# The head of a fused two-block kernel: x as the first transfer, ten weight slots, context in x's place, smaller pieces of h, other products without use

**Profile.** One profiled execution on the slowest core, in us unless ns is written; L12 is line 12 of the kernel. 1 busy time (PEld: TensorE's weight loads), 2 busy tenths in 40 slices (PEclk: granted clock), 3 DMA queues, 4 the chain that ended last, 5 costly groups with the idle time before them and its releaser, 6 DMA issues.

```text
span 2837.4 us, 50597 instructions
## 1 busy us (share of the span) xinstructions
PE 2744.3 (97%) x22181; PEld 2597.8 (92%) x22181; DVE 1808.4 (64%) x2227; ACT 1250.1 (44%) x1377; POOL 272.5 (10%) x330
## 2 busy tenths in 40 slices
PE   6899999999999999999999999999999999999998
PEld 4698878798988998989999999989999999999998
DVE  3368767688777545557556555696667765467753
ACT  5323444445443334444444436545444443344444
POOL 0022002120111000002122130003000000000000
PEclk8899999999999999999999999999999999999999
DMA  9866535574776554435545554450345555555554
GB/s 405 327 233 247 197 131 202 204 277 162 258 248 231 191 194 167 164 138 190 179 171 175 178 172 151 149 178 16 121 169 194 195 191 194 199 195 194 190 189 142
DMA packets 93180, 546.88 MB, mean 193 GB/s; under 512 B 12673, under 2 KB 12961, under 8 KB 48033
## 3 DMA queue, kind: packets, MB, share of 16 engines
q1 hardware_dynamic: 69552, 466.39, 46.1%
q0 software_dynamic: 20480, 67.13, 6.9%
q10 hardware_dynamic: 2928, 10.15, 0.9%
HBM read 541.51 MB, written 2.10 MB: 192 GB/s over the span
## 4 chain that ended last, share of the span: by engine, by line
PE 68%; DVE 6%; ACT 2%; issue 2%; DVEq 0%; ACTq 0%
PE bank L743 67%; DVE r L2199 2%; ACT r L1494 1%; DVE f L2759 1%; PE bank L811 1%; DVE f L2823 0%; DVE f L2820 0%; ACT f L1852 0%; DVE f L2238 0%; DVE f L2812 0%; ACT L1840 0%; DVE f L2571 0%; DVE f L2588 0%; DVE f L2581 0%; DVE f L2583 0%
## 5 line engine op out<-in xcount | busy, mean ns | idle before, releaser
L743 PE MATMUL bank<-r,r 128*128 128x256 f32 (+1 forms) x19596 | 2387.5, 284 | 31.6 <-DVE r L2199 13.8
L743 PEld LDWEIGHTS bank<-r,r 128*128 128x128 f32 x19596 | 2320.9, 189 | 86.8 <-DVE r L2199 19.1
L2199 DVE TENSOR_TENSOR r<-f,r 128x2048 fp32r<-128x2048 f32 (+2 forms) x447 | 962.0, 2153 | 678.6 <-ACT r L1494 676.4
L1494 ACT CAST r<-f 128x2048 fp32r<-128x2048 f32 (+2 forms) x447 | 792.3, 1774 | 842.4 <-PE bank L743 632.0
L743 PE MATMUL bank<-f,f 128*128 128x128 f32 (+9 forms) x2000 | 316.8, 366 | 33.5 <-ACT f L1529 7.4
L743 PEld LDWEIGHTS bank<-f,f 128*128 128x128 f32 (+2 forms) x2000 | 215.7, 175 | 90.9 <-issue 37.6
L2238 DVE SCALAR_TENSOR_TENSOR f<-f,f,f 128x512 f32<-128x512 f32 x240 | 179.8, 749 | 52.4 <-DMA f<-in_later 36.4
L3084 POOL DMA_DIRECT2D f<-in_later x256 | 137.8, 539 | 776.6 <-DVE f L2238 468.0
L2759 DVE SCALAR_TENSOR_TENSOR f<-f,f,f 128x255 f32<-128x255 f32 (+1 forms) x272 | 134.3, 496 | 8.8
L1511 ACT COPY f<-bank 128x512 f32<-128x512 f32 x149 | 83.9, 584 | 101.3 <-PE bank L743 94.7
L3093 POOL TENSOR_TENSOR f<-f,f 32x512 f32<-32x512 f32 x24 | 60.7, 2528 | 654.6 <-DVE f L2697 654.6
(11 more groups left out here) (238 smaller groups left out, 961.3 us busy)
## 6 DMA issues: line engine op xcount, KB each, us to landing
f<-in_units SPq DMA_DIRECT2D x346, 1024.0 KB, 4.8
f<-in_units SPq DMA_DIRECT2D x124, 768.0 KB, 4.3
f<-in_later POOLq DMA_DIRECT2D x256, 256.0 KB, 4.4
f<-in_units SPq DMA_DIRECT2D x8, 576.0 KB, 4.9
f<-in_x ACTq DMA_DIRECT2D x2, 1024.0 KB, 14.9
f<-in_ctx ACTq DMA_DIRECT2D x2, 1024.0 KB, 11.1
f<-in_x_turned ACTq DMA_DIRECT2D x1, 2048.0 KB, 13.3
out<-f SPq DMA_DIRECT2D x4, 256.0 KB, 4.2
```

The lines of the kernel that those rows point to most:

```text
L743: return e.matmul(o, lhsT, rhs, start=start, stop=stop, skip_group_check=True)
L1494: e.copy(unit_view(high[HIGH_OF[u]][1], u), unit_view(raw[RAW_OF[u]][0], u)).then_inc(*up("w_hi", ("hi", u)))
L2199: e.tensor_tensor(unit_view(raw[RAW_OF[u]][1], u), unit_view(raw[RAW_OF[u]][0], u), unit_view(high[HIGH_OF[u]][1], u).bitcast(F32), ALU.su ...
```

**Old kernel.**

| what | value |
|---|---|
| median of three runs | 2841.09 us (2839.34 to 2844.94) |
| profiled execution, its own time | 2839.53 us |
| its span in the profile | 2837.4 us |
| PE busy | 2744.3 us, 97% |
| DVE busy | 1808.4 us, 64% |
| ACT busy | 1250.1 us, 44% |
| rate of the transfers from 60 to 70 us | 427 GB/s, DMA share 1.01 |
| mean rate over the span | 193 GB/s |

**Task.**

```python
def modulation(cvec, ada_w, ada_b):
    m = jax.nn.silu(cvec) @ ada_w + ada_b
    return jnp.split(m, 3, axis=-1)

def modulate(x, shift, scale):
    return layer_norm(x) * (1.0 + scale) + shift
...
        sh_l, sc_l, g_l = [m[:, None, :] for m in modulation(c, ada_w[i], ada_b[i])]
        h_lat = modulate(x, sh_l, sc_l)
...
            sh_c, sc_c, g_c = modulation(c_ctx, ada_w[i], ada_b[i])
            h_ctx = modulate(xc, sh_c, sc_c)
...
    z = h @ w_in
    c_q, c_kv, k_pe, q_b, k_b, v_b, gate = jnp.split(z, splits, axis=-1)
```

**Change tried.** The two halves of x are issued by the weights' queue ahead of all weights, instead of by ScalarE behind the columns (a table of small vectors). The small constants of the start (identity, eps and the like) become the last 131 columns of that table, so their own transfer goes. The context is loaded into the tile of x once x is turned, and the tile that it had becomes two more weight slots: ten in the head. h is rounded, subtracted and waited for in pieces of two K-tiles (128 model columns each), not four. The turns of x stand earlier and evenly between the units of ada; ScalarE copies one block of ada and one high part earlier. One product without use each stands behind the second and third unit of every scale block but that of q = 1, and three ahead of c_q in place of four; their bank is another.

Of the diff, the packing of the constants into the columns is left out.

```diff
@@ -298,7 +299,7 @@
 IN_HEAD = len(HEAD) - 4
-RAW_OF = [(u - IN_HEAD) % 8 if u < IN_HEAD else (u - IN_HEAD) % SLOTS for u in range(len(UNITS))]
+RAW_OF = [(u - IN_HEAD) % 10 if u < IN_HEAD else (u - IN_HEAD) % SLOTS for u in range(len(UNITS))]
 SPLIT = list(itertools.accumulate((L.split for L, _, _ in UNITS), initial=0))
@@ -536,10 +537,12 @@
 
-        C, CE = K.const("base"), K.const("early")
-        ident, twice, eps, ones, mean = CE["ident"], CE["twice"], CE["eps"], C["ones"], C["mean"]
+        C = K.const("base")
+        ones, mean = C["ones"], C["mean"]
         spread = piece(K.base + cmaps["base"][0]["spread"][0], 1024, F32R)
         col = K.take(COLS)
+        early = {k: col[:, FIRST_EARLY + c:FIRST_EARLY + c + n] for k, (c, n) in cmaps["early"][0].items()}
+        ident, twice, eps = early["ident"], early["twice"], early["eps"]
         first_col, n_col = {}, 0
@@ -576,7 +579,8 @@
         mark = R.at
-        xt, ct = R.take(2, D), R.take(2, D)
+        xt = R.take(2, D)
+        extra = [(piece(R.base + R.at + UNIT * i, UNIT, F32), piece(R.base + R.at + UNIT * i, UNIT, F32R)) for i in range(2)]
         R.at = (R.size - UNIT) // 8 * 8
@@ -588,6 +592,7 @@
         raw.insert(4, (piece(R.base + R.at + UNIT, UNIT, F32), piece(R.base + R.at + UNIT, UNIT, F32R)))
+        raw += extra
         raw += [(piece(K.base + acc_at + UNIT * i, UNIT, F32), piece(K.base + acc_at + UNIT * i, UNIT, F32R)) for i in range(2)]
@@ -727,6 +732,8 @@
         def sync_program(e):
+            for t in range(2):
+                e.dma_start(xt[:, t, :], a["x"][0, t * 128:(t + 1) * 128, :]).then_inc(*up(f"x_in{t}", ("x landed", 2 + t), by=16))
             for u, (L, k0, k1) in enumerate(UNITS):
@@ -811,10 +818,10 @@
 
-        srcs = [ct[:, 0, :], ct[:, 1, :], xt[:, 0, :], xt[:, 1, :]]
+        srcs = [xt[:, 0, :], xt[:, 1, :], xt[:, 0, :], xt[:, 1, :]]
 
         def pe_turn_x(e, tt, g0):
-            e.wait_ge(*at("const early"))
+            e.wait_ge(*at("columns"))
             e.wait_ge(*at("normed", tt))
@@ -833,14 +840,14 @@
             o = claim(e, SIDE, "adaT", blk)
-            e.wait_ge(*at("const early"))
+            e.wait_ge(*at("columns"))
             e.wait_ge(*at("out", "ada", blk))
...
         def pe_warm_head(e, n):
-            b = LINS[banks.turn.get(LINS, 0) % len(LINS)]
+            b = SIDE[banks.turn.get(SIDE, 0) % len(SIDE)]
             if banks.holds.get(b) is not None:
@@ -854,22 +861,25 @@
             def by_h(name, n):
-                pe_unit(e, name, n, held[name], plain, lambda kt: [("h", kt // 4)])
+                pe_unit(e, name, n, held[name], plain, lambda kt: [("h", kt // 2)])
 
             e.wait_ge(*at("cv laid"))
-            ada(0, 0, 1)
+            ada(0, 0)
             pe_turn_x(e, 2, 0)
+            ada(0, 1)
+            pe_turn_x(e, 2, 2)
             ada(0, 2)
-            pe_turn_x(e, 2, 2)
+            pe_turn_x(e, 3, 0)
             ada(0, 3)
+            pe_turn_x(e, 3, 2)
             ada(4, 0)
             pe_ada_turn(e, 0)
-            pe_turn_x(e, 3, 0)
-            ada(4, 1)
-            pe_turn_x(e, 3, 2)
-            ada(4, 2, 3)
+            for n in (1, 2):
+                ada(4, n)
+                pe_warm_head(e, 1)
+            ada(4, 3)
             pe_ada_turn(e, 4)
-            pe_warm_head(e, 4)
+            pe_warm_head(e, 3)
             by_h("cq", 0)
@@ -893,7 +903,10 @@
                 pe_ada_turn(e, q + 1)
-                ada(q + 5, 1, 2, 3)
+                for n in (1, 2):
+                    ada(q + 5, n)
+                    pe_warm_head(e, 1)
+                ada(q + 5, 3)
                 pe_ada_turn(e, q + 5)
@@ -1518,9 +1531,6 @@
             e.dma_start(col, a["columns"]).then_inc(*up("columns", ("columns",), by=16))
-            act_const(e, "early", CE)
-            for t in range(2):
-                e.dma_start(xt[:, t, :], a["x"][0, t * 128:(t + 1) * 128, :]).then_inc(*up(f"x_in{t}", ("x landed", 2 + t), by=16))
             e.wait_ge(*at("columns"))
@@ -1541,19 +1551,20 @@
             act_h(e, 0)
+            e.wait_ge(*at("ps", "xh", 3, 3))
             for t in range(2):
-                e.dma_start(ct[:, t, :], a["ctx"][0, t * 128:(t + 1) * 128, :]).then_inc(*up(f"ctx_in{t}", ("x landed", t), by=16))
+                e.dma_start(xt[:, t, :], a["ctx"][0, t * 128:(t + 1) * 128, :]).then_inc(*up(f"ctx_in{t}", ("x landed", t), by=16))
             act_hi(e, LIN["cq"].us[1])
...
             act_normalise(e, 0)
+            act_ada_copy(e, 1)
             for g in range(4):
                 act_turned(e, 0, g)
-            act_ada_copy(e, 1)
             act_deviation(e, 1)
             act_normalise(e, 1)
+            act_hi(e, LIN["qb0"].us[0])
             for g in range(4):
                 act_turned(e, 1, g)
-            act_hi(e, LIN["qb0"].us[0])
             for q in (1, 2, 3):
@@ -1606,11 +1617,12 @@
             e.wait_ge(*at("out", "xh", 3, 3))
-            for x in range(4 * q, 4 * q + 4):
-                v = HL[:, x, :]
-                e.activation(v, v, ACT.Identity, bias=mod[0][:, x, 0:1], scale=mod[0][:, 16 + x, 0:1]).then_inc(*up("act_h"))
-            e.wait_ge(*now("act_h"))
-            e.copy(HLhi[:, 4 * q:4 * q + 4, :], HL[:, 4 * q:4 * q + 4, :]).then_inc(*up("act_h", ("h hi", q)))
+            for p in (2 * q, 2 * q + 1):
+                for x in (2 * p, 2 * p + 1):
+                    v = HL[:, x, :]
+                    e.activation(v, v, ACT.Identity, bias=mod[0][:, x, 0:1], scale=mod[0][:, 16 + x, 0:1]).then_inc(*up("act_h"))
+                e.wait_ge(*now("act_h"))
+                e.copy(HLhi[:, 2 * p:2 * p + 2, :], HL[:, 2 * p:2 * p + 2, :]).then_inc(*up("act_h", ("h hi", p)))
 
@@ -2231,7 +2243,7 @@
                     if n < 16:
-                        e.wait_ge(*at("used", max(u for u in range(IN_HEAD) if RAW_OF[u] == 6)))
+                        e.wait_ge(*at("used", max(u for u in range(IN_HEAD) if RAW_OF[u] == 8)))
                     ins = e.tensor_scalar(o, w, s, None, ALU.mult)
@@ -2283,6 +2295,7 @@
             dve_h(e, 0)
+            dve_h(e, 1)
             dve_lo(e, LIN["cq"].us[1])
@@ -2293,7 +2306,8 @@
                 dve_lo(e, LIN["cq"].us[2 * q])
-                dve_h(e, q)
+                dve_h(e, 2 * q)
+                dve_h(e, 2 * q + 1)
                 dve_lo(e, LIN["cq"].us[2 * q + 1])
@@ -2307,10 +2321,10 @@
 
-        def dve_h(e, q):
-            e.wait_ge(*at("h hi", q))
-            v = slice(4 * q, 4 * q + 4)
-            e.tensor_tensor(HLr[:, v, :], HL[:, v, :], HLhi[:, v, :].bitcast(F32), ALU.subtract).then_inc(*up("dve_h", ("h", q)))
+        def dve_h(e, p):
+            e.wait_ge(*at("h hi", p))
+            v = slice(2 * p, 2 * p + 2)
+            e.tensor_tensor(HLr[:, v, :], HL[:, v, :], HLhi[:, v, :].bitcast(F32), ALU.subtract).then_inc(*up("dve_h", ("h", p)))
 
```

More of the change, by code:

```diff
@@ L111 @@
            ("conv", "conv_qkv_w_2", 120), ("fconv", "conv_ffn_w_2", 264)]
-COLS = sum(n for _, _, n in COLUMNS)
+FIRST_EARLY = sum(n for _, _, n in COLUMNS)
+COLS = FIRST_EARLY + 131
 ENDS = (("oA", 3), ("oF", 1, 3), ("oM", 3), ("oX", 1, 3))
@@ L267, in pack_columns @@
     return np.ascontiguousarray(np.concatenate(
-        [np.asarray(inputs[src], np.float32).reshape(n, 128).T for _, src, n in COLUMNS], axis=1))
+        [np.asarray(inputs[src], np.float32).reshape(n, 128).T for _, src, n in COLUMNS] + [constants()["early"][1]], axis=1))
 LATER_STEPS_OF = {"ckv": (5, 5, 5, 5), "kpe": (3, 2, 2, 2), "qb1": (2, 1, 1, 1), "kb": (2, 1), ("gate", 2): (1, 1, 1, 1),
@@ L3168 @@
     for name, (cols, v) in constants().items():
-        arrays["const_" + name] = v
+        if name != "early":
+            arrays["const_" + name] = v
         cmaps[name] = (cols, v.shape[1])
```

**Estimate beforehand.** The weight stream was taken to limit the first 130.5 us, TensorE what follows. The start's 5 us and two rounds' 6 sum to 11, say 11.5 with smaller waits: 2829.5 us, range 2822 to 2837.

**After the run.** Run time stayed within half a per cent, down by 0.32%.

The changed kernel takes 2832.24 us (median of eight runs, 2829.95 to 2836.71), the kernel before 2840.93 us beside it: ratio 0.9968, 95% interval 0.9957 to 0.9979. That is 8.7 us less.

The account below looks back on a forecast made before the run.

Parts of the forecast that it names:

- The stream stands still because the slots are full, and two more slots cover the gap: Rounds ahead of c_q's unit 6: queue gaps of about 6 and 4 us; two more megabytes in flight last about 5 us.
- A round gains 3 us: Each of two 31.5 us rounds: 3.0 us of waits and about 1.5 of clock, less about 1.5 for products; 6 together.
- The two added products of a round: Products without use in each round: at most 1.1 us each, about 1.5 us net cost.
- x as the first transfer, one product less and halved pieces: Start of the kernel: first turn of x about 7 us earlier, of which about 5 us are kept.
- The context comes only after x is turned: Start of the kernel: the context arrives no later than now; nothing booked.
- What follows is TensorE without a pause: From c_q's units 6 and 7 on, after the first 130.5 us: the whole shift reaches the end.
- The strongest way to no gain: TensorE limits the rounds, products cost 4 us in full, later context holds its turns: 2838 us; within 0.2% given 0.16.

**Why the prediction held in its sum, and where its terms were wrong.**

The forecast was 2829.5 us (2822 to 2837), the time 2832.24. That the sum came so close is in part luck: the start gave 1.25 us where 5 were booked, and the two rounds 9.8 where 6 were. A round is here the stretch from the first product that needs the columns of h made just before to the same place of the next; the two rounds ran from 66.92 to 130.46 us before the change.

The main cause of the measured 8.7 us is the two added weight slots. In the kernel before, with eight, the transfer queue stood still about 10 us in two rounds, TensorE then waited 3 us a round for weights, and behind the wait the second round began at a lower granted clock. Ten slots alone, in the old order, took the kernel from 2841.79 to 2829.97 us, ratio 0.9957 (0.9940 to 0.9973), which is no less than the whole change gave (0.9968, 0.9957 to 0.9979). The products without use alone gave 0.9993 (0.9983 to 1.0002).

The slots are enough for the gain, but they are not the only way to most of it. The whole change with eight slots, its products without use kept, still took only 2836.31 us, ratio 0.9978 (0.9968 to 0.9987), and this interval overlaps that of the whole change. Without those products the slots show clearly in the new order as well: 2837.59 us with eight (0.9989, 0.9980 to 0.9999), 2826.93 us with ten (0.9946, 0.9931 to 0.9960).

1. *The stream stands still because the slots are full, and two more slots cover the gap.* Right. In the changed kernel the DMA share is 1.01 from 70 to 80 and from 100 to 110 us, where it was 0.40 and 0.60, and in the rounds no wait for weights is left. With ten slots alone the share is 0.84 and 1.01, and no wait for weights is left either.

2. *A round gains 3 us: 3.0 of waiting, about 1.5 of clock, less about 1.5 for two products.* The size was too small, and the gain in clock has two causes, not one: the rounds gained 4.66 and 5.15 us. The waiting went in full. The clock gave more than booked: the first 84 products of a round went from 12.53 and 11.99 to 10.02 and 9.94 us, 2.5 and 2.1 us. In the second round the slots suffice for that, by taking away the wait: with ten slots alone its first 84 products take 9.94 us. The Trainium skill, "TensorE: Matmul & The Clock Gate", section "HAM oscillation — how this bites in real kernels", describes a clock that falls while TensorE waits for transfers, so that the next tile starts slow. The traces agree: with eight slots and no products between the units, a wait of 2.87 us stands ahead of products that take 11.77 us, at a granted clock of 0.66 in that stretch, and with ten slots and no products the clock at this place is 1.00. In the first round the slots did not do it: with ten slots alone, in the old order, the 84 products still take 12.59 us, and in the new order with eight slots they take 10.18. Ahead of them TensorE turns a block of the modulation (128x2) behind a wait for ScalarE's copy, here before and after the change:

```profile
65.18 1.74 PE L743 MATMUL bank<-f,f 128*128 128x2 f32 x8 [2.11 <-ACT f L1580]
```
```profile
64.78 1.02 PE L750 MATMUL bank<-f,f 128*128 128x2 f32 x8 [0.85 <-ACT f L1591]
```

In the old order the rounding of a high part on ScalarE (1.91 us) stands directly ahead of that copy; the new order has it earlier. All three kernels with the old order show the wait of 2.11 us and 11.77 to 12.59 us behind it, all five with the new order 0.85 us and 10.00 to 10.18. That it is this one copy, and not another part of the new order, no run shows.

3. *The two added products of a round cost at most 1.1 us each, about 1.5 us net.* Right in sign, and each holds TensorE 1.06 us; the net cost was somewhat larger, as with ten slots nothing is left in the rounds for them to fill. Without the products between the units, the rounds fall from 26.87 and 26.86 to 24.47 and 25.17 us, by 2.4 and 1.7 us, and c_q's unit 6 begins 3.6 us earlier (115.77 instead of 119.40), at a clock of 1.00; the kernel took 2826.93 us, against 2832.24 us with them. The intervals of the two ratios, measured on two occasions, just touch (0.9931 to 0.9960, and 0.9957 to 0.9979), so the trace carries this point. With eight slots and the new order the products do help the second round, whose first 84 products take 10.04 us with them and 11.77 without; the times, 2836.31 and 2837.59 us, cannot be told apart. At the start they help even with ten slots: without them c_q begins 1.06 us later, at a clock of 0.66 from 30 to 40 us (0.83 with them). So by the trace the change should do without the four in the rounds; no run kept the two at the start alone.

4. *x as the first transfer, one product less and halved pieces give 5 us.* This is the term that was most mis-sized. The first turn came 6.25 us earlier (13.90 instead of 20.15), c_q 2.76 us earlier (37.02 instead of 39.78), and the round of q = 1 only 1.25 us (65.67 instead of 66.92). Two things hold it. The stream carries the same bytes at the same rate (426 and 425 GB/s from 10 to 20 us), so x first puts the weights behind it: TensorE's first product came at 12.04 us, not 7.39, and the last unit of block 4 was waited for and began at 30.27 us, where before the last two units of this block ran from 30.91 us. Then the context sets the next stage: its transfer is issued at 36.63 us, hardly earlier than before (37.39), and TensorE stands 2.46 us ahead of its first turn and 1.34 us ahead of the second pair, which waits for ScalarE's copies; these now stand behind the copy of the ada block. With eight slots and no products between units, the start's parts began c_q 0.94 us earlier and the round of q = 1 not at all (66.99 us), and the kernel took 2837.59 us, ratio 0.9989 (0.9980 to 0.9999). With x put back behind the columns and all else changed it took 2835.77 us, ratio 0.9974 (0.9962 to 0.9986), too near the whole change to tell what x first is worth.

5. *The context comes only after x is turned, no later than before, and costs nothing.* It did not become later, but that was the wrong question: by not becoming earlier the 3.8 us of waiting ahead of its turns (2.46 and 1.34) stayed in the way of what x had gained. That is read from the trace; no run issued the context earlier.

6. *What follows is TensorE without a pause, so the shift reaches the end.* Nearly. c_q's unit 6 begins 11.06 us earlier, as the sum of 11 said (5 + 6 booked, 1.25 + 9.8 found), and the profiled span is 9.0 us shorter. But TensorE does pause again further on. The same products stand 13.1 us earlier near 350 us (337.62 instead of 350.75) and 8.4 us near 680 us (674.51 instead of 682.88). About 3 us of the loss lie between 625 and 648 us of the changed kernel, where TensorE stands 1.57 and 1.14 us for low parts of weights that came late. ScalarE's waits for weights, before from 395 to 675 us and after from 383 to 667 us:

```profile
ACT r L1494 <- DMA f<-in_units: 9.0, 5, 4.3
```
```profile
ACT r L1507 <- DMA f<-in_units: 22.2, 8, 5.9
```

In the profile with ten slots alone and in that of the change without its products the lead behind this place is 10.9 and 13.7 us (11.1 and 14.7 at c_q's unit 6), so most of the loss does not follow from the slots. What made that execution wait there is not settled.

The strongest way to no gain named a loss that came true: the products cost in full, 4.1 us in the two rounds (4 was named). It did not take away the gain, because the waits and the clock gave more than was booked.

**What to carry to other kernels.**

When a stream of transfers pauses because its slots are full, count its pauses and what they do to the clock behind them, and give it the slots first; products without use belong only where TensorE still waits after that. Remove them again where the stream runs through: a filler that costs nothing in an idle place costs its full length in a busy one. Where two remedies mend one pause, try each alone: here the slots by themselves gave as much as the whole change (2829.97 us against 2832.24), and the change without its products in between gave the shortest time (2826.93 us). An operand that arrives earlier pays only up to the next thing that the same stage waits for, so look for the second-latest input (here the weights, then the context) before booking the whole lead.

**What was not expected of the hardware.**

In the changed kernel without the products between the units the granted clock stayed at 1.00 through the rounds, although TensorE waits 0.85 us for a copy ahead of each ada turn. With x behind the columns one wait of 3.23 us and one of 1.32 us were followed by a stretch at 0.58, nearly the lower level of 1.2 GHz, where a turn took 1.97 us instead of 1.06. In the changed kernel waits of 2.46 and 1.34 us at the same place left the clock at 1.00. The ten runs with x behind the columns lie in two groups, 2830.03 to 2831.45 and 2835.37 to 2839.27 us; that this clock parts them was not shown, since only one of them has a profile.
